# Own slots for gate and modulation rows, and a new order at the border of the first two mixers

**Trace summary.** One profiled execution on the slowest core, in us unless ns is written; L12 is line 12 of the kernel. 1 busy time (PEld: TensorE's weight loads), 2 busy tenths in 40 slices (PEclk: granted clock), 3 DMA queues, 4 the chain that ended last, 5 costly groups with the idle time before them and its releaser, 6 DMA issues.

```text
span 1295.7 us, 19538 instructions
## 1 busy us (share of the span) xinstructions
PE 1255.5 (97%) x7706; PEld 1116.0 (86%) x7706; DVE 892.7 (69%) x967; ACT 646.9 (50%) x838; POOL 158.8 (12%) x216
## 2 busy tenths in 40 slices
PE   5897899999999999999999999999999999999998
PEld 5886799888888899978888888988888998988887
DVE  7769676676666767977766667766667687666665
ACT  5433545464444456854644444544445676644442
POOL 6100100088300120000200000100001221200000
PEclk9998899999999999969999999999999999999999
DMA  9797485445555462322455554555554543465551
GB/s 340 271 322 260 166 289 198 164 163 195 190 184 183 130 217 77 117 80 94 167 195 194 194 194 162 195 187 184 187 189 161 164 163 124 168 196 194 194 194 66
DMA packets 169345, 236.89 MB, mean 183 GB/s; under 512 B 5332, under 2 KB 148864, under 8 KB 168256
## 3 DMA queue, kind: packets, MB, share of 16 engines
q1 hardware_dynamic: 168128, 234.57, 54.0%
q0 software_dynamic: 752, 0.86, 0.3%
q10 hardware_dynamic: 400, 0.56, 0.1%
HBM read 234.92 MB, written 1.05 MB: 182 GB/s over the span
## 4 chain that ended last, share of the span: by engine, by line
PE 86%; DVE 6%; ACT 3%; DMA 2%; POOL 1%; issue 1%; ACTq 0%; DVEq 0%; POOLq 0%
PE acc L2381 23%; PE acc L2383 12%; PE acc L2417 5%; PE acc L2418 5%; PE acc L2419 5%; PE acc L2399 3%; PE acc L2400 3%; PE acc L2401 3%; PE acc L2918 2%; DVE wlo L1472 2%; PE acc L2807 2%; PE acc L2435 2%; PE acc L2437 2%; PE acc L2436 2%; DVE region L1479 2%; PE acc L2331 1%
## 5 line engine op out<-in xcount | busy, mean ns | idle before, releaser
L1472 DVE TENSOR_TENSOR wlo<-raw,whi 128x2048 fp32r<-128x2048 f32 (+1 forms) x201 | 453.9, 2260 | 201.0 <-ACT whi L782 199.7
L782 ACT ACTIVATE whi<-raw 128x2048 fp32r<-128x2048 f32 (+1 forms) x201 | 378.3, 1886 | 187.4 <-PE acc L2419 113.1
L2381 PE MATMUL acc<-hT,whi 128*128 128x512 f32 x1280 | 320.2, 392 | 0.7 <-ACTq L863 0.7
L2381 PEld LDWEIGHTS acc<-hT,whi 128*128 128x128 f32 x1280 | 232.4, 189 | 44.2 <-issue 1.0
L2383 PEld LDWEIGHTS acc<-hT,wlo 128*128 128x128 f32 x1280 | 174.6, 190 | 12.5
L2383 PE MATMUL acc<-hT,wlo 128*128 128x256 f32 x1280 | 178.5, 282 | 0.0
L2417 PE MATMUL acc<-whi,sT_hi 128*128 128x512 f32 x320 | 126.2, 395 | 6.8 <-ACT bias L985 5.3
L2418 PE MATMUL acc<-wlo,sT_hi 128*128 128x512 f32 x320 | 125.8, 393 | 0.0
L2419 PE MATMUL acc<-whi,sT_lo 128*128 128x512 f32 x320 | 125.2, 391 | 0.0
L2399 PE MATMUL acc<-whi,hT 128*128 128x256 f32 x416 | 120.2, 289 | 1.1 <-DVE hT L1543 1.1
L2400 PE MATMUL acc<-wlo,hT 128*128 128x256 f32 x416 | 117.6, 283 | 0.0
(11 more groups left out here) (363 smaller groups left out, 1966.4 us busy)
## 6 DMA issues: line engine op xcount, KB each, us to landing
raw<-in_ffn_w_in_dram SPq DMA_DIRECT2D x88, 1024.0 KB, 5.1
raw<-in_ffn_w_out_dram SPq DMA_DIRECT2D x44, 1024.0 KB, 5.0
raw<-in_w_in_dram SPq DMA_DIRECT2D x18, 1024.0 KB, 5.7
raw<-in_w_ada_dram SPq DMA_DIRECT2D x16, 1024.0 KB, 5.8
raw<-in_diff_w_in_dram SPq DMA_DIRECT2D x12, 1024.0 KB, 5.2
raw<-in_nsa_w_in_dram SPq DMA_DIRECT2D x10, 1024.0 KB, 5.2
proj<-in_w_ada_dram SPq DMA_DIRECT2D x16, 512.0 KB, 9.0
raw<-in_w_out_dram SPq DMA_DIRECT2D x8, 1024.0 KB, 5.1
```

The lines of the kernel that those rows point to most:

```text
L782: nc.scalar.activation(whi[:, w % SPL, 0:n], raw[:, r % RAW, 0:n], ACT.Copy).then_inc(hi_ready, 1)
L1472: nc.vector.tensor_tensor(wlo[:, w % SPL, 0:n], raw[:, r % RAW, 0:n], whi_f[:, w % SPL, 0:n], ALU.subtract).then_inc(raw_done, 1)
L2381: nc.tensor.matmul(o, hi[:, kt, cs], hT[:, :, kt, :], start=kt == 0, stop=False)
```

**Old kernel.**

- time, median of 3 runs: 1289.54 us (1288.94 to 1290.67)
- the profiled execution's own time: 1297.51 us
- its span: 1295.7 us
- mean granted TensorE clock: 0.982
- busy share of the span: TensorE, VectorE, ScalarE, GpSimd: 97%, 69%, 50%, 12%
- chain that ended last: TensorE, VectorE, ScalarE, DMA: 86%, 6%, 3%, 2%
- VectorE began the first split of a `w_in` chunk after the row chunks: at 58.77 us
- ScalarE began to square tile 1's output product: at 147.45 us
- TensorE began the second mixer's first product: at 154.77 us
- TensorE began to transpose tile 1 for the second mixer: at 157.67 us
- HBM read: 234.92 MB, 182 GB/s over the span

**Reference program.**

```python
def first_block(x, c, w_ada, b_ada, g_pre, w_in, w_conv, w_pool, pool_scale, w_out, g_post):
    c_act = silu(c)
    for l in range(2):                      # two mixers; the change acts in l = 0 and where l = 1 begins
        shift, scale, gate = split(c_act @ w_ada[l] + b_ada[l], 3)          # w_ada[l]: 1024 x 3072
        h = rms_norm(x, g_pre[l]) * (1 + scale) + shift
        u_a, b_a, c_a, gate_a, u_p, gate_p = split(h @ w_in[l])             # w_in[l]: 1024 x 3072
        y_a = b_a * causal_depthwise_conv(c_a * u_a, w_conv[l]) * silu(gate_a)
        y_p = causal_multiscale_pool(u_p, w_pool[l], pool_scale[l]) * silu(gate_p)
        y = concatenate([y_a, y_p]) @ w_out[l]                              # w_out[l]: 1024 x 1024
        x = x + gate * rms_norm(y, g_post[l])
    return x
# second_block: two layers, each x += 0.5*swiglu(...); x += attention(...); x += 0.5*swiglu(...)
```

**Modification.** The four gate chunks and the first six modulation chunks of `w_ada[1]` leave the ring and go through two slots of their own: `scratch`, and the part of `region` that otherwise holds `xT` and later `y1`. The last two modulation chunks stay in the ring. SyncE requests side item i when item i - 2 is used up, at the places of its program that `SIDES_AHEAD` gives. VectorE's order of sides, splits and other work changes, and ScalarE's order of splits and evictions slightly. At the border, the last pair of output chunks of mixer 0 completes tile 0 first (`tile_first=True`), with `sum_modulation(1, 0)` ahead of tile 1's product, and `modulation(1, 0)` and `normalise(0, 4)` come ahead of tile 1's gating.

```diff
@@ -59,6 +59,8 @@
 PAIR_RING = 3
+SIDES = [("gate", 0, c) for c in range(4)] + [("ada", 1, kt) for kt in range(KD - 2)]
+SIDES_AHEAD = {8: 1, 10: 2, 11: 2, 12: 2, 13: 2, 14: 1}
 PAIRS_AHEAD = {0: 2, 1: 2, 2: 1, 3: 1, 4: 1, 5: 1}
@@ -97,12 +99,9 @@
     items = [("w", "row", kt) for kt in range(KD)]
-    cols = [("w", "in1", 0, c) for c, _ in COLS1]
     outs = [("w", "out1", 0, c) for c in OUT1_ORDER]
-    gate = [("gate", 0, c) for c in range(4)]
-    ada = [("ada", 1, kt) for kt in range(KD)]
-    items += cols[0:2] + gate[0:2] + cols[2:3] + gate[2:4] + ada[0:1] + cols[3:4] + ada[1:2] + cols[4:5] + ada[2:4]
-    items += cols[5:6] + ada[4:6] + outs[0:1] + ada[6:7] + outs[1:2] + ada[7:8] + outs[2:4]
+    items += [("w", "in1", 0, c) for c, _ in COLS1]
+    items += outs[0:1] + [("ada", 1, KD - 2)] + outs[1:2] + [("ada", 1, KD - 1)] + outs[2:4]
     side = [("gate", 1, c) for c in range(4)]
@@ -195,6 +194,7 @@
         acc_pair = region[:, 0:2 * 512].rearrange("p (f s n) -> p f s n", f=2, s=2)
+        side_raw = (scratch[:, :], region[:, 3072:5120])
         zeros = wlo[:, SPL - 1, 0:512]
@@ -288,6 +288,8 @@
         pair_done = sem("pair_done")
+        side_landed = [sem(f"side_landed{i}") for i in range(2)]
+        side_done = sem("side_done")
         pair_sums = sem("pair_sums")
@@ -465,6 +467,17 @@
+            def load_side(i):
+                if i == 0:
+                    sp.wait_ge(ss_ready, TT)
+                elif i == 1:
+                    sp.wait_ge(feat_hi, KD)
+                else:
+                    sp.wait_ge(side_done, i - 1)
+                src = source(SIDES[i])
+                sp.dma_start(side_raw[i % 2].rearrange("p (k n) -> p k n", k=2), src).then_inc(side_landed[i % 2], 16)
             def ffn_loads(q, r0):
@@ -485,7 +498,7 @@
-            r = n_pair = 0
+            r = n_pair = n_side = 0
             while r < len(items):
@@ -493,6 +506,9 @@
                         sp.dma_start(x[:, :, :], a["x"][0].rearrange("(t p) n -> p t n", p=P)).then_inc(x_landed, 16)
+                    for _ in range(SIDES_AHEAD.get(r, 0)):
+                        load_side(n_side)
+                        n_side += 1
                     for _ in range(PAIRS_AHEAD.get(r, 0)):
@@ -998,13 +1014,11 @@
             features(0)
-            split_to(1)
+            split_to(2)
             features(1)
-            split_to(2)
-            split_to(3)
+            split_to(4)
             features(2)
-            split_to(4)
-            split_to(5)
+            split_to(6)
             features(3)
@@ -1022,9 +1036,9 @@
             split_to(b0 + 5)
+            evict_cols(3, 1)
             high_y(0, 4)
             high_y(0, 6)
-            evict_cols(3, 1)
             split_to(b0 + 6)
@@ -1466,6 +1480,7 @@
             raw_at = [0]
+            side_at = [0]
@@ -1493,6 +1508,25 @@
                     dve.sem_inc(ada_ready, 1)
+            def side(n):
+                for _ in range(n):
+                    i = side_at[0]
+                    kind, l, c = SIDES[i]
+                    dve.wait_ge(side_landed[i % 2], 16 * (i // 2 + 1))
+                    if i:
+                        dve.wait_ge(side_done, i)
+                    if kind == "ada":
+                        add_row(acc_ada[:, 0:2 * D], side_raw[i % 2], c).then_inc(side_done, 1)
+                    else:
+                        dst = acc_ada[:, 2 * D:3 * D]
+                        step(add_row(dst, side_raw[i % 2][:, 0:D], 2 * c))
+                        add_row(dst, side_raw[i % 2][:, D:2 * D], 2 * c + 1).then_inc(side_done, 1)
+                    side_at[0] += 1
+                    if (kind, c) == ("gate", 3):
+                        dve.wait_ge(side_done, i + 1)
+                        dve.sem_inc(ada_ready, 1)
@@ -1777,13 +1811,23 @@
                     b0 = w_at[("in1", 0, COLS1[0][0])]
+                    side(1)
+                    stream_to(b0)
+                    side(1)
+                    stream_to(b0 + 1)
+                    side(2)
+                    stream_to(b0 + 2)
+                    side(2)
                     stream_to(b0 + 3)
+                    side(2)
+                    stream_to(b0 + 4)
                     modulation(0, 1)
-                    stream_to(b0 + 4)
                     lambda_parts()
+                    side(1)
+                    stream_to(b0 + 5)
+                    side(1)
+                    dve.wait_ge(side_done, len(SIDES))
                     pooled_y(0)
-                    stream_to(b0 + 5)
-                    ada_chunks(2)
                     dve.wait_ge(proj_ready, 10)
@@ -1840,14 +1884,13 @@
                         gate_row[:, :], ALU.mult))
-                    if tt:
-                        normalise(0, 4)
-                        modulation(1, 0)
                     dve.wait_ge(rs_ready, n_rs)
...
                         stream_to(w_at[("in1", 1, IN1_ORDER[0])])
+                        modulation(1, 0)
+                        normalise(0, 4)
@@ -2422,7 +2465,7 @@
-            def out_pair(w_a, kts_a, ready_a, w_b, kts_b, ready_b, entry=None, tile_first=False):
+            def out_pair(w_a, kts_a, ready_a, w_b, kts_b, ready_b, entry=None, tile_first=False, modulate=False):
@@ -2446,6 +2489,8 @@
                     part(w_b, kts_b, tt, nh).then_inc(y_ps, 1)
+                if modulate:
+                    sum_modulation(1, 0)
                 if tile_first:
@@ -2665,10 +2710,8 @@
                          w_at[("out1", l, d)], [2 * d, 2 * d + 1], (s_ready, n_s + 4),
-                         entry=0 if l else None, tile_first=bool(l))
+                         entry=0 if l else None, tile_first=True, modulate=l == 0)
                 n_s += 4
-                if l == 0:
-                    sum_modulation(1, 0)
```

**Predicted.** The prediction took the shared ring of three slots, with no engine full, to hold the stretch back; 6 us from the earlier last w_out split plus about 2 us at the border made 8 us: 1281.5 us, range 1276.5 to 1287.5 us.

**Outcome.** About level: a run takes 0.37% less time than it did.

| | before | after |
|---|---|---|
| time, median | 1290.37 us (15 runs) | 1286.67 us (15 runs, 1283.29 to 1289.43) |
| ratio | | 0.9963, 95% interval 0.9949 to 0.9976 |
| span of the profiled execution | 1295.7 us | 1281.8 us |
| mean granted TensorE clock in it | 0.982 | 0.989 |

The ratio times 1290.37 us is a gain of 4.8 us, with an interval of 3.1 to 6.6 us. The medians alone lie 3.7 us apart: two of the 15 runs before took over 1296 us, which the ratio counts as well. Forecast were 8 us.

The account below looks back on a forecast made before the run.

Parts of the forecast that it names:

- 6 us by the slots: First mixer: ten of twelve side items leave the ring, weights are requested earlier, last w_out split ends 6 us sooner.
- 2 us by the border: Border to the second mixer: about 2 us more from covered idle time and the higher clock.
- the mark: First mixer: the last w_out split ends near 131 us instead of 137.4 us.
- no engine was full: From 60 us to near 155 us; TensorE busy 8.26 of 15 us from 105 us, 7.20 of 10 from 150 us.
- the shared ring: Three slots hold the stretch back: ScalarE's splits wait 25.4 us for w_in chunks and 11.5 us for w_out chunks.
- an end near 123 us: VectorE's splits, side items and other work, about 64 us from 58.77 us, would end there without a gap.
- 8 us of gaps for waits: Allowance on VectorE's work, so the last w_out split ends near 131 us.
- The order of the requests in SyncE's queue: A side request that waits for its own slot still blocks the requests queued behind it; no separate size given.
- tile 1's product and the modulation sums would lie beside tile 0's chain: At the border, tile 1's product (about 5.5 us) and the sums overlap tile 0's chain; tile 1's own chain only partly covered.
- the second mixer's first product would start 8 us earlier: At the border, this product, near 155 us before, starts about 8 us earlier.
- covered idle time and the higher clock: At the border, these two give about 2 us beyond the 6 us.
- TensorE is full behind 160 us: Behind the border TensorE is full, so the gain of 8 us, 0.6%, should last.

**Why the prediction was right in direction and too large in size.**

The change made the kernel 4.8 us faster (ratio 0.9963, 0.9949 to 0.9976). The main cause is shown: the slots for the side items and ScalarE's new order of the row splits together make it 9.6 us faster (0.9926, 0.9898 to 0.9954; 7.5 us by the medians alone) when the border is left as it was. The new border gives part of that back, about half by the best figures. The forecast was 8 us, made of 6 us by the slots and 2 us by the border.

**The slots, 6 us: the mark was met, in part by luck.** The forecast said that side items held up the weights in the ring and that the last w_out split would end near 131 us instead of 137.4 us. It ended at 130.6 us. The slots alone, in the kernel before, gave 6.5 us (4.1 to 8.8). But the mark was met for two reasons, and the forecast knew one: the slots alone moved it by 2.8 us, not 6 us, and ScalarE's order alone by 2.5 us. The timed gain of the slots includes 6 us; by the medians alone it is 4.1 us, and by the moment at which the second mixer's output is squared 4.2 us.

**ScalarE's order of the row splits: a term that was missing.** The diff moves the split of row 6 ahead of the last features. The forecast did not count it. ScalarE had stood idle for 5.5 us there, the split then ran behind the features, and TensorE waited 2.4 us for it with the row products. The reorder alone made the kernel 4.3 us faster (0.9967, 0.9947 to 0.9986), with the row products' first part copied at 57.0 us instead of 61.5 us.

**What limits the stretch: VectorE, by the forecast; the transfers, by the runs.** The forecast said that no engine was full and that the shared ring held things back; it summed VectorE's work to an end near 123 us and allowed 8 us of gaps for waits, but gave the transfers no term. In the kernel before, the DMA engines were busy for 0.91 of the time from 105 us to 120 us, at 342 GB/s. The gaps were there (the end came at 130.6 us), and their cause is the transfers: from 60 us to 105 us the changed kernel moved 351 GB/s with its DMA engines busy for 0.98 of the time, and ScalarE still waited 22.0 us for w_in chunks, against 25.4 us before. With each side transfer cut to a quarter of its bytes and everything else in place, the last w_out split ended at 123.7 us, close to where VectorE's work alone was summed to, and the kernel was 12.9 us faster than before (0.99, 0.9876 to 0.9923). The third w_in chunk was requested at 58.91 us with full and with small side transfers, and could be split at 69.8 us and at 65.8 us: the same request, 4 us less of transfer. The order of the requests in SyncE's queue also delays them, as the forecast said: the fourth w_in chunk's slot was free at 60.7 us in the changed kernel, but the request went out at 70.1 us, behind a side request that waited for its own slot. What that costs, with the DMA engines this full, was not tried.

The Trainium skill, in "DMA: Bandwidth & Descriptors", section Measured, gives a single core 425 GB/s for a transfer of 16 MB and 341 GB/s for one of 1 MB, issued from GpSimd. The 351 GB/s that this trace shows, with 1 MB items issued from SyncE, lie between the two.

**The border, 2 us: the step that failed.** The forecast said that tile 1's product and the modulation sums would lie beside tile 0's chain, that the second mixer's first product would start 8 us earlier, and that covered idle time and the higher clock would add 2 us. The overlap failed: the first product started 5.6 us earlier, less than the 6.8 us by which the last w_out split did, and TensorE's waits ahead of it grew from 2.9 us to 5.1 us. With the new border alone the kernel took 0.3 us less to 3.9 us more (ratio 1.0014, 0.9998 to 1.003), and in the changed kernel the border costs about 4.8 us by the difference of two ratios, 0.9963 and 0.9926, whose intervals overlap a little (3.8 us by the medians alone). In the profiles the time from the last w_out split to the first product is 17.0 to 17.4 us in four executions with the old border and 18.6 to 21.8 us in four with the new one. The traces show three things that go against the forecast:

- TensorE works in order. Tile 0 is normalised at 141.7 us, but it is turned only behind tile 1's product, at 143.1 us. What was won on tile 0's side, 1.9 us in its squaring against the old border (134.2 us, 136.1 us), is not used.
- Tile 1 comes later. Its squaring stands 9.1 us behind tile 0's instead of 5.1 us, because 3.6 us of sums and one more group of six matmuls (1.4 us) now lie between them. Before, ScalarE took up tile 1's squaring some 1 us after its product, so the distance grew by 4.0 us and not by 5.0 us. With the old border in the changed kernel it began at 141.2 us, with the new one at 143.3 us. Tile 1's squaring also stands ahead of tile 0's features on ScalarE, with a split of 1.9 us between. When that split was moved behind the first half of them, the first product and tile 1's last features came 1 us sooner against the squaring; the time (0.9969, 0.9949 to 0.9989) is too coarse to show it. How much of the price is tile 1's delay alone is not shown.
- The sums stand ahead of a dense product. In three of the four profiled executions with the new border tile 1's product ran in part at half clock and took 8.3, 8.2 and 7.2 us (mean granted clock 0.64, 0.66 and 0.76), against 5.6 us at full clock in the fourth. In the four executions with the old border the sums came behind the product, which ran at full clock. That the sums bring the fall is argued from this order; no run left them out or moved them alone.

The Trainium skill, in "TensorE: Matmul & The Clock Gate", Part 1, says that the engine's clock has two levels and that the moment of a change varies between runs of the same kernel. The traces agree as far as they go: the same product ran at 1.00 in the changed kernel and at a mean of 0.64 in the kernel with the new border alone, though these are two kernels and not two runs of one.

**The gain lasts.** The forecast held that TensorE is full behind 160 us. The first product was 5.6 us earlier, the second mixer's squaring 6.4 us, and the timed gain is 4.8 us (3.1 to 6.6). That fits, and no run shows that anything is lost behind the border.

**What to carry to other kernels.**

When a diff has several parts, give each a term in the sum, the small reorder too: look for a place where an engine stands idle just ahead of a step that another one will soon need. A slot of its own for a slow consumer's data takes away the waits of a shared ring only until the transfers themselves are full; add up the bytes of the stretch before counting on more. Completing one tile first pays only if the engine that has to take it up next comes free at once, and if the other tile's work is not made later by what is put between.

**What the runs showed of the hardware.**

A stretch of very small products (32 of 128x1, 3.6 to 4.2 us) keeps TensorE busy by the profile, and yet in seven of the eight profiled executions (before, the changed kernel and six variants of the two) the granted clock went to half in it or within two microseconds of its end; in the eighth, the changed kernel's, it did so only behind the next product. In the four with the old border waits of TensorE followed too, so the small products are not shown to be the sole reason. In the kernel with the old border, the slots and ScalarE's order, the row behind the sums has the half clock for all of its 4.7 us:

```profile
140.00:143.80 3.80, 3.79 (x33) 3.69 (x31) 3.48 (x3) 3.51 (x5) 2.30 (x4) 0.94 0.18 22
143.80:148.50 4.70, 1.97 (x8) 1.57 (x8) 3.46 (x7) 3.30 (x8) 0.14 (x2) 0.50 0.53 206
```

Where the fall lies decides the price: on a product of 5.6 us it cost 1.6 to 2.7 us, while on tile 0's eight transposes it cost 0.9 us (1.97 us at half clock before, 1.04 us at full clock after the change). With a place that varies from execution to execution, one profile at such a border says too little: those of the changed kernel and of the old border had spans of 1281.8 us and 1281.7 us, and their timed ratios were 0.9963 and 0.9926.
